# A decoder step with dilated attention and a pooled branch: U placed behind group three's keys and values, whose data pass through DRAM

### What does this kernel compute?

```python
D_MODEL, SEQ, DEC_BATCH, HEAD_DIM = 1024, 2048, 8, 128
ATTN_PATTERNS = ((128, 1), (512, 4), (2048, 16))      # three groups of 4 heads
POOL_WINDOWS = (2, 4, 8, 16)

def mixer_inputs(x, c, ...):
    shift, scale, gate = split(silu(c) @ w_ada + b_ada, 3)
    h = rms_norm(x, norm_g) * (1 + scale) + shift
    q, k, v, z_a, u_b, z_b, g_a, g_b = split(h @ w_in)  # 1536, 1536, 1536, 512, 512, 512, 1024, 1024 columns
    q = rms_norm(q, q_gain) * HEAD_DIM ** -0.5          # per head
    k = rms_norm(k, k_gain)

# attention: query t reads keys t, t-d, ..., t-window of its group; the three
# groups are combined by their softmax denominators; key and value rows are kept:
kv_new.append(stack([k, v])[:, L - min(window, L):])
# pool: trailing mean of u_b over 2/4/8/16 tokens minus the token, then w_pool
# sample: the same for one new token, against 128/512/2048 stored rows, which
# come out shifted by one row with the new row behind them
ya = (a * silu(z_a)) @ w_a_out
yb = (p * silu(z_b)) @ w_b_out
y  = x + gate * ((sigmoid(g_a) * ya + sigmoid(g_b) * yb) @ w_out)
```

### Which lines change?

- The list has group three's keys and values ahead of U.
- The key ring has four places (KST), and keys are transposed and copied three jobs after their product (TURN) instead of two.
- Group three's transposed keys go to a staging buffer in mixed, from there to DRAM (k2_dram), and come back in one load into K2T, whose layout and use in the scores change with it. Group three's values go to the key ring, from there to the output tensor, and V2 is loaded from the output.
- Stores of kept rows and staged keys are issued by ScalarE instead of SyncE.
- The gate's loads and matmuls run within jobs 3 to 16, in buffers that lie in V0.
- The sample rows are copied in 31 pieces instead of 63, between job 5 and Q.
- The means are spread over 21 jobs; window sums 5 and 7 move to GpSimd, low parts 3 and 4 of the means from GpSimd to VectorE.

```diff
+KST, TURN = 4, 3
...
     keys_values(1)
+    keys_values(2)
     blocks("U", 4)
-    keys_values(2)
     blocks("Q", GROUPS * HEADS)
...
-            [("K2T", [P, HEADS, 4, P], F32), ("V2", [P, 4, HE], F32), ...
+            [("K2T", [P, 2 * CLASSES, 2 * P], F32), ("V2", [P, 4, HE], F32), ...
...
-            [("kst", [P, 3, 2 * E], F32), ("sq", [P, 2, CW], F32)],
+            [("kst", [P, KST, 2 * E], F32), ("sq", [P, 2, CW], F32)],
...
+        gate_in = V0[:, TILES0 - 6:, :].rearrange("p (b a) e -> p b (a e)", b=GATE_BUFS)
+        k2_dram = nc.dram_tensor("k2_dram", [2 * CLASSES, P, 2 * P], F32, kind="Internal").ap()
...
+        ring_at = {**KJ, **{n: len(KJ) + V2J[n] for n in V2J}}
+        staged_rows = lambda n: mixed[:, K2J[n] % STAGES, 0:2 * E]
...
-        MEAN_AT = [V0_LAST + 1 + i for i in (0, 1, 1, 3, 5, 6, 7, 7)]
+        MEAN_AT = [V0_LAST + 1 + i for i in (0, 1, 1, 4, 8, 12, 16, 20)]
-        POOL_WINDOWS = PRE_ORDER + (3, 4, 6)
-        POOL_LOWS = (3, 4)
+        POOL_WINDOWS = PRE_ORDER + (3, 4, 5, 6, 7)
+        POOL_LOWS = ()
...
-        GATE_LOAD = {first_of("U") + 5: range(GATE_BUFS), Q0 + 4: ..., Q0 + 8: ...}
-        GATE_RUN = {Q0 + 3: range(GATE_BUFS), Q0 + 7: ..., Q0 + 11: ...}
-        GATE_BIAS = ZB0
+        GATE_LOAD = {3: range(GATE_BUFS), 8: range(GATE_BUFS, 2 * GATE_BUFS), 11: range(2 * GATE_BUFS, KT)}
+        GATE_RUN = {7: range(GATE_BUFS), 10: range(GATE_BUFS, 2 * GATE_BUFS), 13: range(2 * GATE_BUFS, KT)}
+        GATE_BIAS = 16
...
-                for g, n in ((2, 48), (1, 12), (0, 3)):
+                for g, n in ((2, 24), (1, 6), (0, 1)):
...
-                COPY_FROM, COPY_TO = 8, HOOKS[-1]
+                COPY_FROM, COPY_TO = 5, Q0 - 3
...
+                    if n == Q0 + 6:
+                        for i in range(STAGES):
+                            sp.wait_ge(staged[i], stage_moves(i, len(K2J)))
+                        for i in range(KST):
+                            sp.wait_ge(k_out[i], 16 * sum(o % KST == i for o in k_outs))
+                        sp.dma_start(K2T[:, :, :], k2_dram.rearrange("i p x -> p i x")).then_inc(g2_in, 16)
+                        rows_of = t["kv2"][:, :, 1, :].rearrange("t p e -> (t p) e").rearrange("(m j) e -> m j e", j=CLASSES)
+                        sp.dma_start(V2[:, :, :], rows_of).then_inc(g2_in, 16)
...
+                def keys_out(n):
+                    act.wait_ge(kst_ready, KJ[n] + 1)
+                    nc.scalar.dma_start(kept(n), kst[:, KJ[n] % KST, :]).then_inc(k_out[KJ[n] % KST], 16)
+                def keys_T_out(n):
+                    act.wait_ge(kT_evac, KJ[n] + 1)
+                    nc.scalar.dma_start(k2_dram[K2J[n]], staged_rows(n)).then_inc(staged[K2J[n] % STAGES], 16)
...
+                        if n in V2J:
+                            act.wait_ge(kT_done, min(ring_at[n] - KST + 1, len(KJ)))
+                            act.wait_ge(k_out[ring_at[n] % KST], k_out_count(ring_at[n] - KST))
...
-                    if n - 2 in KJ:
-                        key_transposes(n - 2)
+                    if n - TURN in KJ:
+                        key_transposes(n - TURN)
```

More of the change, by code:

```diff
@@ L249, in build @@
             "k_sq k_ms k_rs kst_ready kT_done kT_evac small_done rows_ready sel_done").split())
-        k_out = [sem(f"k_out{i}") for i in range(3)]
+        k_out = [sem(f"k_out{i}") for i in range(KST)]
         q_sq, q_sum, q_ms, q_rs = (sem(n) for n in ("q_sq", "q_sum", "q_ms", "q_rs"))
@@ L262, in build @@
             "sT_done s_neg s_exp p_ready pback_done p_read vw_ready as_done as_ready").split())
-        V2_BUFS = 4
+        STAGES = 4
         stored, copied = sem("stored"), sem("copied")
-        v2_moved = [sem(f"v2_moved{i}") for i in range(V2_BUFS)]
+        staged = [sem(f"staged{i}") for i in range(STAGES)]
+        g2_in, v_out, pstate_in = sem("g2_in"), sem("v_out"), sem("pstate_in")
         dve_step, pool_step = sem("dve_step"), sem("pool_step")
@@ L272, in build @@
         KJ, QJ = in_order("K"), in_order("Q")
-        V2J = {n: i for i, n in enumerate(n for n in jobs_of("V") if JOBS[n]["g"] == 2)}
-        v2_rows = lambda n: sza[:, V2J[n] % V2_BUFS, 0:2 * E]
+        K2J, V2J = ({n: i for i, n in enumerate(n for n in jobs_of(kind) if JOBS[n]["g"] == 2)} for kind in "KV")
+        ring_at = {**KJ, **{n: len(KJ) + V2J[n] for n in V2J}}
+        staged_rows = lambda n: mixed[:, K2J[n] % STAGES, 0:2 * E]
+        stage_moves = lambda i, before: 16 * sum(j % STAGES == i for j in range(before))
         SMALLS = [n for n, u in enumerate(UNITS) if u["row"] is not None or u["kind"] == "U"]
@@ L332, in build @@
         PARTS_AT = {at + 1 + i: (p + 1, (2 * i, 2 * i + 1)) for p, at in enumerate(ROOT_AT) for i in range(KT // 2)}
-        GATE_LOAD = {first_of("U") + 5: range(GATE_BUFS), Q0 + 4: range(GATE_BUFS, 2 * GATE_BUFS), Q0 + 8: range(2 * GATE_BUFS, KT)}
-        GATE_RUN = {Q0 + 3: range(GATE_BUFS), Q0 + 7: range(GATE_BUFS, 2 * GATE_BUFS), Q0 + 11: range(2 * GATE_BUFS, KT)}
-        GATE_BIAS = ZB0
+        GATE_LOAD = {3: range(GATE_BUFS), 8: range(GATE_BUFS, 2 * GATE_BUFS), 11: range(2 * GATE_BUFS, KT)}
+        GATE_RUN = {7: range(GATE_BUFS), 10: range(GATE_BUFS, 2 * GATE_BUFS), 13: range(2 * GATE_BUFS, KT)}
+        GATE_BIAS = 16
+        GATE_OVER = min(n for n in jobs_of("V") if JOBS[n]["tile"] == TILES0 - 6)
         AT = [(slice(i * PIECE, (i + 1) * PIECE), PIECE) for i in range(3)] + [(None, HISTORY)]
@@ L386, in build @@
         kept_out = lambda g, tile: (tile >= TILES0 - 2, tile == 2, True)[g]
-        k_outs = [KJ[n] for n in KJ if kept_out(JOBS[n]["g"], JOBS[n]["tile"])]
+        v_outs = [n for n in jobs_of("V") if JOBS[n]["g"] < 2 and kept_out(JOBS[n]["g"], JOBS[n]["tile"])]
+        k_outs = [ring_at[n] for n in ring_at if kept_out(JOBS[n]["g"], JOBS[n]["tile"])]
         k_outs += 2 * [KJ[n] for n in KJ if JOBS[n]["g"] == 0 and JOBS[n]["tile"] == TILES0 - 1]
-        k_out_count = lambda i: 16 * sum(o % 3 == i % 3 for o in k_outs if o <= i)
+        k_out_count = lambda i: 16 * sum(o % KST == i % KST for o in k_outs if o <= i)
         all_scores = ps[:, 3:5, :].rearrange("p a b -> p (a b)")
@@ L438, in load_gate, with sample_rows @@
                     sp.dma_start(gate_in[:, k % GATE_BUFS, :], t["gada"][k]).then_inc(gate_landed[k % GATE_BUFS], 16)
-                def outputs(n):
+                def sample_rows(n):
                     j = JOBS[n]
-                    if j["kind"] not in "KV" or not kept_out(j["g"], j["tile"]):
+                    if j["kind"] not in "KV" or j["g"] or j["tile"] != TILES0 - 1:
                         return
-                    g, tile, cols = j["g"], j["tile"], slice(j["half"] * 2 * E, (j["half"] + 1) * 2 * E)
-                    dst = (t["kv0"][tile - TILES0 + 2] if g == 0 else t["kv1"] if g == 1 else t["kv2"][tile])
-                    sample_here = g == 0 and tile == TILES0 - 1
+                    tile, cols = j["tile"], slice(j["half"] * 2 * E, (j["half"] + 1) * 2 * E)
@@ L456, in outputs @@
+                        sp.dma_start(new_row[:, 0, cols], buf).then_inc(moved, 16)
                     else:
                         sp.wait_ge(act_freed, freed_count[n])
[L458 to L464, removed]
@@ L465, in outputs @@
-                        if sample_here:
-                            sp.dma_start(new_dram[6 + j["half"]:7 + j["half"]], V0[row, tile, cols]).then_inc(new_moved, 16)
-                            store(new_row[:, 1, cols], V0[row, tile, cols])
+                        sp.dma_start(new_dram[6 + j["half"]:7 + j["half"]], V0[row, tile, cols]).then_inc(new_moved, 16)
+                        store(new_row[:, 1, cols], V0[row, tile, cols])
                 pieces = []
-                for g, n in ((2, 48), (1, 12), (0, 3)):
+                for g, n in ((2, 24), (1, 6), (0, 1)):
@@ L528, in _ @@
                         sp.wait_ge(new_moved, 64)
-                        for i in range(3):
-                            sp.wait_ge(k_out[(len(KJ) - 3 + i) % 3], k_out_count(len(KJ) - 3 + i))
+                        for i in range(KST):
+                            sp.wait_ge(k_out[(len(KJ) - KST + i) % KST], k_out_count(len(KJ) - KST + i))
                         sp.dma_start(kn, new_dram[0:6].rearrange("(g r) e -> g (r e)", r=2)).then_inc(kn_in, 16)
@@ L562, in _ @@
                 sp.wait_ge(copied, 16 * (len(pieces) + 1))
[L563 to L566, removed]
+                sp.wait_ge(v_out, 16 * len(v_outs))
+                for i in range(KST):
+                    sp.wait_ge(k_out[i], 16 * sum(o % KST == i for o in k_outs))
             @block.gpsimd
@@ L630, in _, with kept, values_out @@
             def _(act):
+                def kept(n):
+                    g, tile, cols = JOBS[n]["g"], JOBS[n]["tile"], slice(JOBS[n]["half"] * 2 * E, (JOBS[n]["half"] + 1) * 2 * E)
+                    return (t["kv0"][tile - TILES0 + 2] if g == 0 else t["kv1"] if g == 1 else t["kv2"][tile])[:, "KV".index(JOBS[n]["kind"]), cols]
```

(76 more changed lines are left out.)

29 lines of the change are left out of this document (14 added, 15 removed).

### What did one profiled run look like?

The page is one execution under the profiler, slowest core; times in us unless marked ns, Lnnn a source line. Parts: engine busy times, 40 slices in busy tenths (PEclk is TensorE's granted clock), DMA queues, the critical chain, the costliest instruction groups (busy, mean ns, idle before and its releaser), DMA issues.

```text
span 523.9 us, 9352 instructions; the slowest of 8 cores (515.6 to 523.9 us)
## 1 busy us (share of the span) xinstructions
PE 461.9 (88%) x3791; PEld 416.5 (80%) x3791; DVE 286.9 (55%) x481; ACT 220.4 (42%) x456; POOL 164.4 (31%) x134
## 2 busy tenths in 40 slices
PE   0648899998999798299999999799999999999797
PEld 0226898998789687298888988689888888899797
DVE  0574877755413999953330037476456565648821
ACT  2234655644421463224443244345654434653330
POOL 0000000190695997000003255557100000077770
PEclk9959899999899989879999999899999999999989
DMA  7999701135312523235944578995543452456431
GB/s 194 323 326 262 248 15 41 28 85 186 107 62 80 182 63 81 91 105 188 296 130 148 168 217 225 274 282 160 205 156 104 138 205 108 145 159 226 155 113 50
DMA packets 28634, 82.93 MB, mean 158 GB/s; under 512 B 4192, under 2 KB 13208, under 8 KB 26304
## 3 DMA queue, kind: packets, MB, share of 16 engines
q1 hardware_dynamic: 28592, 82.34, 50.6%
HBM read 76.49 MB, written 15.82 MB: 176 GB/s over the span
## 4 chain that ended last, share of the span: by engine, by line
PE 61%; DMA 15%; DVE 11%; ACT 4%; issue 4%; SPq 3%; DVEq 0%; ACTq 0%
PE ps L1230 17%; PE ps L1232 16%; PE ps L1231 16%; DMA x_raw<-in_xc 5%; DMA ada_in<-in_ada 4%; DVE means_raw L980 4%; DMA out_kv<-kst 2%; PE ps L1423 2%; DMA gate_in<-in_gada 2%; ACT wH L663 2%; DVE xsq L1117 2%; PE ps L1276 2%; PE ps L1386 2%; ACT xsq L635 1%; PE ps L1404 1%
## 5 line engine op out<-in xcount | busy, mean ns | idle before, releaser
L616 POOL TENSOR_TENSOR wL<-w_raw,wH 128x1024 fp32r<-128x1024 f32 x36 | 87.2, 2436 | 216.2 <-ACT wH L663 216.2
L663 ACT ACTIVATE wH<-w_raw 128x1024 fp32r<-128x1024 f32 (+1 forms) x68 | 80.9, 1203 | 28.3 <-DMA w_raw<-in_ws 28.3
L1230 PE MATMUL ps<-clsH,wH 128*128 128x258 f32 x288 | 86.0, 299 | 1.4 <-DVE QT L954 1.3
L1230 PE MATMUL ps<-wH,hH 128*128 128x256 f32 x288 | 85.2, 296 | 1.1 <-DVE hL L866 1.1
L890 DVE TENSOR_TENSOR wL<-w_raw,wH 128x1024 fp32r<-128x1024 f32 (+1 forms) x32 | 53.9, 1688 | 54.0 <-ACT wH L663 54.0
L1232 PE MATMUL ps<-wL,hH 128*128 128x256 f32 x288 | 82.8, 287 | 0.0
L1231 PE MATMUL ps<-wH,hL 128*128 128x256 f32 x288 | 82.8, 287 | 0.0
L1232 PE MATMUL ps<-clsL,wH 128*128 128x258 f32 x288 | 82.0, 285 | 0.0
L1231 PE MATMUL ps<-clsH,wL 128*128 128x258 f32 x288 | 81.9, 284 | 0.0
L1230 PE MATMUL ps<-wH,clsH 128*128 128x256 f32 x224 | 66.3, 296 | 0.0
L1231 PE MATMUL ps<-wH,clsL 128*128 128x256 f32 x224 | 64.4, 288 | 0.0
(11 more groups left out here) (227 smaller groups left out, 883.8 us busy)
## 6 DMA issues: line engine op xcount, KB each, us to landing
w_raw<-in_ws SPq DMA_DIRECT2D x56, 512.0 KB, 4.2
w_raw<-in_ws SPq DMA_DIRECT2D x12, 1024.0 KB, 6.9
ada_in<-in_ada SPq DMA_DIRECT2D x8, 1024.0 KB, 15.4
out_skv<-in_state SPq DMA_DIRECT2D x39, 172.0 KB, 4.4
x_raw<-in_xc SPq DMA_DIRECT2D x3, 1536.0 KB, 21.3
gate_in<-in_gada SPq DMA_DIRECT2D x8, 512.0 KB, 10.1
out_skv<-in_state SPq DMA_DIRECT2D x24, 168.0 KB, 4.3
out_kv<-kst SPq DMA_DIRECT2D x14, 128.0 KB, 5.5
```

The source lines that it names most:

```text
L616: nc.gpsimd.tensor_tensor(slot_of(wL, n), slot_of(w_raw, n), f32(slot_of(wH, n)), ALU.subtract).then_inc(w_lo_pool, 1)
L663: nc.scalar.activation(slot_of(wH, n), slot_of(w_raw, n), ACT.Copy).then_inc(w_hi, 1)
L1230: nc.tensor.matmul(out, sH, mvH, start=(i == 0), stop=False)
```

### What were the times without the change?

| what | value |
|---|---|
| time, median of 3 runs (lowest, highest) | 532.02 us (529.15, 542.15) |
| the profiled execution | 525.73 us, span of its slowest core 523.9 us |
| spans of the 8 cores | 515.6 to 523.9 us |
| TensorE matmul busy | 461.9 us, 88% |
| VectorE, ScalarE, GpSimd busy | 286.9, 220.4, 164.4 us |
| TensorE's share of the chain that ended last | 61% (DMA 15%, VectorE 11%) |
| DMA | 82.93 MB, mean 158 GB/s |

### What happened to the run time?

Run time went down by 1.5%.

The changed kernel takes 522.0 us (median of four runs, 518.33 to 524.14) against 530.68 us before (529.15 to 542.15). The ratio is 0.9848, with a 95% interval of 0.9809 to 0.9886: a gain of 1.5%, about 8 us, that is sure, where 19.3 us was forecast. The profiled execution's slowest core is core 0, with a span of 522.3 us; the eight cores span 511.4 to 522.3 us. Median times are of all executions, ratios leave out those in which one die ran slower, and in the profiled execution of one experiment (both repairs together) cores 6 and 7 ran at a lower clock (0.925), so its stage times are those of cores 0 to 3.

What follows compares the result with a forecast made beforehand. TensorE was taken to bound the kernel once started, so a change inside pays only from its idle time. Terms: 11.3 + 2 + 5 + 3 - 2 = 19.3 us, from 532 to about 513 us, range 504 to 523.

Steps and rivals of the forecast that it cites:

- the hole before U: At 200 to 225 us, TensorE's largest hole, where U waits for the pooled means: should close, 11.3 us of idle.
- some 2 us of slow clock: At 200 to 225 us, granted clock 0.86: closing the hole there should also give back about 2 us.
- scattered waits for normed keys: Key transposes, 3.5 us idle at 166 to 185 us plus some 3 at scattered stores: 5 of 6.5 us saved.
- The failing step: All new costs, such as ScalarE issues, group three's reload and longer stores: 2 us, with 128 KB stores landing in 5.5 us.
- 3 us of load waits: The gate's matmuls wait 3.1 us for loads; run early, they should give back 3 us, the matmuls themselves only moving.
- strongest way to no gain: Ring places come back after 17 us instead of 12; 16 group-three jobs each wait about 1.2 us, giving 532 us.
- The load of 2 MB: Group three's keys and values, load started six jobs into Q, ten before use: among new costs charged 2 us in all.

Runs made afterwards that it cites:

- both repairs together: The changed kernel with six ring places instead of four and the sample's new key rows normed on VectorE behind Q; ratio 0.9699 (0.9633 to 0.9764).

### Why was the prediction right in its direction and wrong in its size?

The kernel gained about 8 us (522.0 us against 530.68, ratio 0.9848) where 19.3 were forecast. The main cause of the gain is that TensorE no longer stands still while VectorE makes the pooled means. Before, the step from group two's value job next to last to the next job took 13.8 us and the one behind it 5.1 us, where a plain job takes 2.8; now they take 4.3 and 3.6 us, 11 us less. This needs two parts of the change together. U behind group three gives the means 16 more jobs of time, and spreading the means over 21 jobs (with two more window sums on GpSimd and two low parts off it) uses it. With the means packed as before and everything else of the change in place, the kernel took 533.15 us against 530.62 (ratio 1.0066, interval 0.9992 to 1.0139): the gain vanished, and a hole of 10.6 us stood one job further on. That run put the spacing of the means, the window sums and the low parts back together, so which of the three counts most is not shown.

The main cause of the missing gain is a new hole behind it, in group three's values: ScalarE stood at a place of the key ring whose store had not landed, and a copy that TensorE wanted stood behind it. With six places instead of four the kernel took 513.0 us. Point by point:

- The prediction said that the hole before U closes and gives 11.3 us, and that some 2 us of slow clock go with it. It does: 18.9 us in two steps became 7.9, and from 200 to 225 us TensorE's granted clock went from 0.86 to 1.00, its upper level of 2.4 GHz. The idle part of this step held. The clock part held only at that place: from 260 to 280 and from 315 to 335 us the slowest core's clock is 0.83, and over the whole span the mean of the cores is 0.968 before and 0.969 after, so in sum the 2 us of clock were not won. The prediction named the new place of U and the spreading together; with the means packed as before the three steps there took 19.2 us instead of 21.9 before and 10.7 in the changed kernel, so all of the change but the means gives 2.7 us there, since the small rows and the keys behind the window sums wait for VectorE just as U did.
- The prediction said that a fourth ring place and a later transpose take about 5 of 6.5 us of scattered waits for normed keys. In the mean of the cores these waits fell from 8.2 to 5.2 us. What is left stands at group two's keys, where the three first means lie ahead of the norms in VectorE's order; more ring places help little there (4.8 us with six). This term was sized too large by some 2 us.
- The failing step: new costs were put at 2 us in all, because a store lands in 5.5 us and the ring allows three jobs of 4.1 us, 12 us. The ring did not allow 12 us for the store. The store was issued 10 us after the product of its keys had ended (252.2 and 242.1 us), and the product that needed the same place was done at 257.3, so 5.0 us were left to it; a plain job there takes 2.8 us and not 4.1. And 5.5 us was the median of landings that reached 7.7 us on the same core: this store landed in 8.48 us. ScalarE stood 5.1 us before the copy that needed its place (the first 1.5 us of them the product itself was still running), and the copy of U's small rows, which TensorE wanted, stood behind that copy in ScalarE's order. The two steps there took 14.4 us instead of 7.5, 6.9 us more where 2 had been charged for everything, and the granted clock fell to 0.83 after it. On the one core whose store landed in time the first of the two steps took 6.0 us; the other seven took 9.1 to 10.9. With six places in the ring instead of four the kernel took 513.0 us (ratio 0.9697, interval 0.9625 to 0.9769, against 0.9848): about 8 us come back. The prediction had named this mechanism as its strongest way to no gain, with every group-three job waiting a little; it came as one long wait instead. With the sample rows copied in small pieces up to the last attention job as before, the two steps still took 13.2 us (ratio 0.9818): the denser copies account for about 1 us of the hole.
- The prediction said that the gate's matmuls only move and that 3 us of load waits go. The stretch up to group two's keys got 6.6 us longer (3.5 to 6.4 in the traces of its variants), and the stage from Q to the first attention job only 0.9 us shorter. With the gate's move alone in the kernel before, the first stretch got 5.1 us longer, the stage from Q on 4.4 us shorter and the time was the same within its uncertainty (ratio 0.9971, interval 0.9932 to 1.0009). By that interval the move is worth between 3.6 us and nothing; by the stages it is about even. A gain of 3 us is not shown, and not quite excluded.
- What made Q give back less than in that run is a wait the prediction had not seen: two short calculations of the sample's key rows on VectorE, 1.8 us together before and with the gate's move alone, 5.0 us now. Moved behind Q, they let the stage from Q to the first attention job fall from 63.1 to 58.4 us, and the kernel took 514.41 us (ratio 0.9739, interval 0.968 to 0.9797).
- The load of 2 MB that brings group three back from DRAM cost nothing visible: the attention jobs take 101.9 us before and after.

An estimate from these figures of what the 19.3 us lacked: the ring's hole 4.9 more than the 2 charged, the clock 2, the keys' waits 2 and the gate up to 3, about 12 in all where 11 are missing. By stages (means of the cores in one execution each) it was 8.7 us won from group two's keys to Q, 0.9 in Q, 0.8 behind it and 6.6 lost ahead of it. The timed gain is about 8 us. The sum is still open in one respect: six places in the ring and the key rows behind Q together gave a ratio of 0.9699 (0.9633 to 0.9764), no less than the six places alone, so the two prices must not simply be added.

### What carries over to other kernels?

A ring's room is counted from the issue of a store to the next use of its place, in the shortest jobs, and against the longest landing, not the median: here 5.0 us against 8.5 us, where 12 against 5.5 had been assumed. If another copy that TensorE waits for stands behind the ring's in one engine's order, the wait passes on to it. Moving a consumer away from a crowded stretch pays little unless the crowded work is spread as well (2.7 of 11.2 us here); else the next thing in that engine's order inherits the hole. And work of TensorE that is taken out of a stretch pays only down to the next limit there, so look at what stands just behind the wait that is removed.

### What did the runs show of the hardware?

VectorE's operations with two SBUF inputs had very different times for the same shape when GpSimd worked beside them. One product of 4x256 elements took 0.35 us with the key rows normed behind Q, 0.57 to 0.68 us in the kernel before and 2.21 to 2.24 us in the changed one, and within one kernel it was the same on all cores within about 0.1 us. The first addition of the x sums' last piece (128x1024) took 1.2 us on seven cores of the kernel before (1.88 on the eighth), and about 4.1 us on six cores of the changed kernel, 1.3 us on the two others. Slowest cores, before and changed:

```profile
L822 DVE TENSOR_TENSOR xsq<-xsq 128x1024 f32<-128x1024 f32 x1 | 1.2, 1245 | 1.0 <-ACT xsq L635 1.0
```

```profile
L861 DVE TENSOR_TENSOR xsq<-xsq 128x1024 f32<-128x1024 f32 x1 | 4.1, 4130 | 1.0 <-ACT xsq L662 1.0
```

On core 4 of the changed kernel it started at 113.4 us amid GpSimd's copies of 0.67 and 0.22 us, which went on at their pace; at 116.3 us one of the small ones took 1.22 us instead of 0.2, and the addition ended with it at 117.5 us. In the kernel before, the same addition had its turn at once. By these times the operation waited and was not slowed evenly, and it waited through some nine short GpSimd operations. TensorE's waits for these sums, 2.4 us on the slowest core before, were 5.1 us after. The Trainium skill, "SBUF — State Buffer", section "Who interferes with whom", says that a VectorE instruction with two SBUF inputs contends with a GpSimd instruction that reads SBUF, and that the order of issue decides who waits. The trace agrees for the product: of 0.35 us by itself, it started 0.4 us into a GpSimd subtraction and ended 0.3 us behind its end, after 2.2 us. The addition fits less well: eight short operations that GpSimd began after it went ahead of it.

The kernel before shows the same within its hole. Two additions of 128x259 took 2.8 us each beside GpSimd's subtractions and 0.6 and 0.5 us some 12 to 14 us later, when GpSimd was idle (start us, us, what; core 2):

```profile
202.12 2.80 DVE x_raw L964
204.92 2.79 DVE x_raw L965
...
215.77 0.61 DVE x_raw L964
216.38 0.53 DVE x_raw L965
```

```profile
202.02 5.17 POOL L623 TENSOR_TENSOR hH<-means_raw,hL 128x1032 fp32r<-128x1032 f32 x2
```

On the five cores where GpSimd had finished its subtractions by then, the first of the two took 0.64 to 0.66 us and not 2.8. No run took GpSimd's work away, so the cause is read from these times.

Stores of 128 KB from one queue landed in 2.0 to 8.5 us in the same stretch of the changed kernel, with weight loads in flight. The Trainium skill, "DMA: Bandwidth & Descriptors", section "Issuing engines are not separate DMA queues", says that DMAs interleave on the same 16 engines whoever issues them. The trace agrees as far as it goes: issued by ScalarE the stores' longest landing was no shorter (8.5 us, and 8.0 us from SyncE before, over all cores). Their median is 2.9 us where it was 5.5, but they are more stores and stand at other times, so this can't be put to the issuing engine.
